# A hybrid decoder layer on eight cores: an earlier load of x, identity products at the head, a low-rank step moved

## What was changed

x of tile 4 is loaded when the block ag0 has landed, no longer when ag1 has. On TensorE the low rank of tile 2 goes behind the first v0 block, and the gates and low ranks after it move by one place; ScalarE's `decays_q(0)` and `decays_k(0)` move ahead in its order. TensorE multiplies the identity by itself 14, 2 and 5 times, into the accumulator `po`, which is unused then.

```diff
-    uses += [..., ("hT", 3), ("lr", 2)]
-    uses += [("v0", 0), ("gl", 2), ("lr", 3), ("v0", 1), ("gl", 3), ("v0", 2), ("v0", 3)]
+    uses += [..., ("hT", 3)]
+    uses += [("v0", 0), ("lr", 2), ("v0", 1), ("gl", 2), ("lr", 3), ("v0", 2), ("gl", 3), ("v0", 3)]
...
         sy.wait_ge(s_Q, 2)
         sy.wait_ge(s_wTb, 1)
-        sy.wait_ge(ld_w["ag1"], 16)
+        sy.wait_ge(ld_w["ag0"], 16)
         load_xn(G)
...
+        def keep_running(n):
+            for i in range(n):
+                te.matmul(po[:, 0:128], lhsT=identb[:, :], rhs=identb[:, :], start=True, stop=True)
...
         gate(0)
+        keep_running(14)
         low_rank(1)
         transposed_h(2)
+        keep_running(2)
         gate(1)
         transposed_h(3)
+        keep_running(5)
+        by_token("v0", 0)
         low_rank(2)
-        by_token("v0", 0)
+        by_token("v0", 1)
         gate(2)
         low_rank(3)
-        by_token("v0", 1)
+        by_token("v0", 2)
         gate(3)
-        by_token("v0", 2)
         by_token("v0", 3)
...
         copy_v(0, 0)
+        decays_q(0)
         copy_lr(3)
         log_decay(2)
         copy_v(0, 1)
-        decays_q(0)
+        decays_k(0)
         copy_v(0, 2)
         log_decay(3)
-        decays_k(0)
         copy_v(0, 3)
```

More of the change, by code:

```diff
@@ L56, in list_of_uses @@
     uses = []
-    uses += [("Bs", 0), ("hT", 0), ("Bs", 1), ("lr", 0), ("hT", 1), ("gl", 0), ("lr", 1), ("hT", 2), ("gl", 1), ("hT", 3), ("lr", 2)]
-    uses += [("v0", 0), ("gl", 2), ("lr", 3), ("v0", 1), ("gl", 3), ("v0", 2), ("v0", 3)]
+    uses += [("Bs", 0), ("hT", 0), ("Bs", 1), ("lr", 0), ("hT", 1), ("gl", 0), ("lr", 1), ("hT", 2), ("gl", 1), ("hT", 3)]
+    uses += [("v0", 0), ("lr", 2), ("v0", 1), ("gl", 2), ("lr", 3), ("v0", 2), ("gl", 3), ("v0", 3)]
     uses += [("q", 0), ("q", 1), ("q", 2), ("q", 3), ("k", 0), ("k", 1), ("kdT", 0), ("sc", 0), ("k", 2), ("v1", 0), ("kdT", 1), ("sc", 1),
```

## What the kernel has to compute

```python
def hybrid_layer(x, pre_g, w_in, w_a2, b_a2, ...):
    h = rmsnorm(x, pre_g)
    z = h @ w_in            # a_u a_v a_gate (1024 each), b_q b_k (512 each), b_v b_gate (1024 each), b_lr (16)
    a_out = chunked_sgu(gelu(a_u), gelu(a_v), ...) * silu(a_gate)      # 128 x 128 causal mixing per chunk
    log_a = log_sigmoid(b_lr @ w_a2 + b_a2) / 16
    o = gla_chunked(b_q, b_k, b_v, log_a)                              # gated linear attention, a running state
    b_out = rmsnorm(o, b_norm_g) * silu(b_gate)
    y = concat(a_out, b_out) @ w_out
    return x + rmsnorm(y, post_g)
```

## The kernel as it stood

| | us |
|---|---|
| median of 3 runs (531.21 to 531.56) | 531.49 |
| the profiled execution, its own time | 531.98 |
| its span, slowest core (cores 528.6 to 530.9) | 530.9 |
| TensorE busy with matmuls, slowest core | 508.8 (96%) |
| VectorE / ScalarE / GpSimd busy | 282.0 / 295.9 / 254.5 |

### One profiled run, no edit

The page is one execution under the profiler, slowest core; times in us unless marked ns, Lnnn a source line. Parts: engine busy times, 40 slices in busy tenths (PEclk is TensorE's granted clock), DMA queues, the critical chain, the costliest instruction groups (busy, mean ns, idle before and its releaser), DMA issues.

```text
span 530.9 us, 13535 instructions; the slowest of 8 cores (528.6 to 530.9 us)
## 1 busy us (share of the span) xinstructions
PE 508.8 (96%) x5092; PEld 342.2 (64%) x5092; DVE 282.0 (53%) x582; ACT 295.9 (56%) x581; POOL 254.5 (48%) x262
## 2 busy tenths in 40 slices
PE   3799999799999999999999999999999999999995
PEld 1486567687456667585767658476775857676672
DVE  3647486154234547374564647464463746646362
ACT  3664664456432755556475656637565564656461
POOL 5690152357633545536354553625455363536441
PEclk9999999989999999999999999999999999999999
DMA  7999999973252322322332231242223113312011
GB/s 193 173 170 168 183 168 171 188 128 116 94 167 89 100 62 90 50 82 61 70 101 62 91 79 54 61 86 84 60 90 81 61 54 69 101 21 95 17 41 41
DMA packets 42082, 51.40 MB, mean 97 GB/s; under 512 B 31201, under 2 KB 31329, under 8 KB 42018
## 3 DMA queue, kind: packets, MB, share of 16 engines
q1 hardware_dynamic: 36546, 31.74, 21.9%
q0 software_dynamic: 4896, 18.38, 20.4%
q10 hardware_dynamic: 576, 0.40, 0.2%
HBM read 51.73 MB, written 8.39 MB: 113 GB/s over the span
## 4 chain that ended last, share of the span: by engine, by line
PE 83%; DVE 5%; DMA 5%; issue 2%; ACT 2%; POOL 2%; another core or an unknown queue 1%; DVEq 0%; ACTq 0%; POOLq 0%; SPq 0%
PE pb L393 28%; PE pb L382 27%; PE po L498 18%; DMA xn<-x 2%; DMA wreg<-x 2%; PE pb L441 1%; PE pb L473 1%; PE po L462 1%; PE po L457 1%; DMA boT<-bo 1%; PE pb L428 1%; POOL edk L1176 1%; PE pb L406 1%; PE pb L515 1%
## 5 line engine op out<-in xcount | busy, mean ns | idle before, releaser
L393 PE MATMUL pb<-hT,wi_ag 128*128 128x128 bf16 x1024 | 61.5, 222 | 3.0 <-ACT vg L709 3.0
L393 PEld LDWEIGHTS pb<-hT,wi_ag 128*128 128x128 bf16 x1024 | 59.9, 99 | 3.3 <-issue 3.1
L393 PE MATMUL pb<-hT,wi_au 128*128 128x128 bf16 x1024 | 59.9, 219 | 0.0
L382 PE MATMUL pb<-wi_v,hT 128*128 128x512 bf16 x256 | 59.8, 386 | 0.0
L393 PEld LDWEIGHTS pb<-hT,wi_au 128*128 128x128 bf16 x1024 | 58.2, 98 | 1.8 <-issue 0.6
L382 PE MATMUL pb<-wi_bg,hT 128*128 128x512 bf16 x256 | 58.2, 379 | 0.0
L382 PE MATMUL pb<-wi_av,hT 128*128 128x512 bf16 x256 | 58.0, 379 | 0.0
L1213 POOL TENSOR_TENSOR xr<-xr,t 128x1024 f32<-128x1024 f32 x15 | 35.2, 2350 | 38.0 <-DVE t L1009 38.0
L1176 POOL TENSOR_TENSOR edk<-cs 128x256 f32<-128x256 f32 (+1 forms) x44 | 40.3, 948 | 25.9 <-DVE cs L898 25.9
L1199 POOL TENSOR_TENSOR usg<-usg,t 128x1024 f32<-128x1024 f32 x13 | 30.7, 2359 | 34.0 <-DVE t L973 34.0
L498 PE MATMUL po<-wreg,boT 128*128 128x512 bf16 x192 | 45.4, 379 | 0.9 <-DVE boT L954 0.9
(11 more groups left out here) (198 smaller groups left out, 958.5 us busy)
## 6 DMA issues: line engine op xcount, KB each, us to landing
xr<-x SPq DMA_DIRECT2D x16, 512.0 KB, 4.3
out<-xr SPq DMA_DIRECT2D x15, 512.0 KB, 2.7
xn<-x SPq DMA_DIRECT2D x12, 512.0 KB, 5.0
wreg<-w_out POOLq DMA_DIRECT2D x2, 2048.0 KB, 31.7
wi_v<-w_in POOLq DMA_DIRECT2D x2, 1024.0 KB, 19.1
wi_bg<-w_in POOLq DMA_DIRECT2D x2, 1024.0 KB, 29.1
wi_av<-w_in POOLq DMA_DIRECT2D x2, 1024.0 KB, 39.6
wi_au<-w_in POOLq DMA_DIRECT2D x2, 1024.0 KB, 48.0
```

The source lines that it names most:

```text
L382: ins = te.matmul(pt[:, :], lhsT=hT[:, c, :], rhs=wi[what][:, c, :], start=(c == 0), stop=(c == 7))
L393: ins = te.matmul(pt[:, j * 128:(j + 1) * 128], lhsT=wi[what][:, c, j * 128:(j + 1) * 128], rhs=hT[:, c, :], start=(c == 0), stop=(c == 7))
```

## Timing with the edit

Change in run time: -1.1%.

The changed kernel takes 525.81 us (median of 4 runs, 525.72 to 526.32) against 531.52 us (4 runs, 531.21 to 531.85): a ratio of 0.9893, 95% interval 0.9878 to 0.9908, so 5.7 us less. The forecast was 527.2 us, range 525.0 to 529.8. Medians here leave out the few executions in which cores of a die ran at a lower granted clock and took 577 to 621 us.

A forecast was written before the change was run, and what follows sets the result against it. TensorE was taken to bound the kernel where the change acts, except at the head and the load of x for tile 4. Sum: -1.4 - 5.1 + 2.2 = -4.3 us, so 527.2 us, range 525.0 to 529.8.

The forecast's parts named there:

- the idle time: TensorE idling behind ScalarE's late gelu, which waits for x of tile 4: 2.95 us, claimed to go.
- the slow matmuls behind it: The next 64 TensorE matmuls take 5.33 us instead of 3.74; the 1.59 us was claimed to go.
- the transpose's wait: The transpose of tile 4 on TensorE waits 0.56 us more; claimed to go with the earlier load.
- a wait of 2.2 us: New TensorE wait for ag1, landing at about 94.3 instead of 92.0 us because x shares the DMA engines.
- this wait eats the head's gain: The new wait for ag1, about 2.2 us, was claimed to eat the head's gain and some more.
- the head gains 1.4 us: At the first v0 block, identity products fill TensorE's idle pieces, bringing full pace before v0: 3.28 - 1.90 = 1.4 us.
- The way to the other side: Tile 3's low rank copied behind a decay awaiting GpSimd, TensorE idling and slowing: near 532.8 us; slower given 0.05.
- the transfers behind have slack: Transfers behind x and ag1 (w_out) were claimed to have slack; no term in the sum.

The follow-up runs named there:

- half the weights: Changed kernel, and kernel before with only x's load moved, both without loads of v1, bg1, av1, au1, ag1: 526.3 us and 527.6 us.

## Afterwards

### Why the prediction was right, and where it missed

The main cause of the 5.7 us is that x of tile 4 lands about 6 us earlier. With that one line changed alone the kernel took 526.82 us, ratio 0.9902 of the 0.9893 that the whole change gives. The traces show the mechanism: from ScalarE's square of that x (it starts when x has landed) to the transpose of tile 4 on TensorE no core of any kernel traced takes less than 9.06 us or more than 9.75, and from the transpose to the end it is 418.1 to 419.2 us. In the mean of the cores the square moved from 101.9 to 96.2 us and the transpose from 111.0 to 105.4. With x that early, the landing of ag1 comes level with it: on five cores of the changed kernel the transpose follows the square by the bare 9.06 us, on the other three, with the slowest, TensorE arrives up to 0.7 us later, 12.83 us behind the landing of ag1.

The prediction's steps:

- That the earlier load takes away the idle time, the slow matmuls behind it and the transpose's wait, 2.95 + 1.59 + 0.56 = 5.1 us: right. All three are gone on the slowest core, and the transpose is 5.6 us earlier. The three terms are less separate than the sum makes them. On two cores of the kernel before the granted clock stayed at 1.00 behind the idle stretch (0.81 or lower on the six others from 102.8 to 112 us), though they had idled as long (3.17 and 3.05 us; the six others 2.60 to 3.96). So their 64 matmuls were not slow; they waited 2.1 us at the transpose instead. One landing had set all of it. The Trainium skill, "TensorE: Matmul & The Clock Gate", section "What's actually happening", gives the engine two states, 1.2 GHz as the default when idle and 2.4 GHz when busy. The traces agree with the two paces: 64 matmuls took 5.33 us behind the idle stretch, on a core where the clock fell, and 3.74 without it.

- That ag1, now sharing the DMA engines with x, lands 2.3 us late and costs a wait of 2.2 us: there, but mis-sized; it measured 1.08 us on the slowest core and 0.5 to 0.8 on five others. This is the step that failed. With 1.08 in place of 2.2 the sum gives 5.4 us less instead of 4.3; the transpose of the slowest core came 5.6 us earlier. The step priced the bytes of x at the rate of the weights. The queues of the changed kernel's slowest core show another price (packets, MB, share of the time of the 16 engines; q1 is SyncE's queue with x, q0 GpSimd's with the weights), first from 85.8 to 93.2 us, where ag1 lands, then from 85.8 to 96.3, where x has landed:

```profile
q0 software_dynamic: 268, 1.03, 90.1%
q1 hardware_dynamic: 84, 0.34, 13.3%
...
q0 software_dynamic: 380, 1.49, 89.1%
q1 hardware_dynamic: 144, 0.52, 14.2%
```

  All of x took 14.2% of 10.5 us, or 1.5 us of the engines, where the step put 2.8; and 1.0 us of it (13.3% of 7.4) lay ahead of the landing of ag1, the rest behind. An estimate from these rows is thus that ag1 came 1.0 us late, in line with the wait of 1.08. Why a byte of x takes so much less time than one of the weights, which are cast to bf16 on their way, no run here shows. The Trainium skill, "DMA: Bandwidth & Descriptors", section "SWDGE vs HWDGE vs iDMA", says that a DMA engine takes turns between the internal queues that GpSimd's transfers and SyncE's go through. The trace agrees once x is under way: from 90 to 93 us the engines moved 76 packets of SyncE's queue and 81 of GpSimd's.

- That this wait eats the head's gain: half right. With the load of ag1 left out altogether the kernel took 526.0 us, the same as with it, since TensorE then waited 0.3 to 1.7 us at the transpose for x itself. And with the earlier load of x alone, under the old head, the wait for ag1 is there on four cores, up to 1.1 us. What holds the head's gain back is the transfers in general, x and ag1, which land when they do whatever TensorE has gained. With x behind ag1 as before, the changed head alone took 531.92 us, ratio 1.0003: nothing. Only where neither landing binds does TensorE's own work set the time: on six of 24 cores with the earlier x and the old head, on none with the changed head. Beside the earlier x the changed head is worth 0.5 us by the ratios, without the load of ag1 0.8, and with half the weights, where x's issue follows TensorE, 1.2. Each pair's intervals overlap, so none of the three is clear of noise, though all point one way. In the mean of the cores traced the transpose of tile 4 came 0.4 us earlier, 0.4 later and 0.1 later with the changed head, so a gain there is not shown.

- That the head gains 1.4 us: a size read off one core. The first v0 block took 3.28 us on the slowest core of before, but 1.92 to 3.28 over the eight; changed, 1.89 on every core whose eight matmuls are all in the trace. Some of that goes into a new wait ahead of v0, for its weights on most cores (0.4 to 1.1 us). The q products start 0.6 us earlier in the mean and 0.85 on the latest core. Between the slowest cores of the two traces it is 1.4 (30.08 to 28.66), but these are different cores in different executions: that the sum fits them so well with 1.4 in it is in part luck. That the pace is full before v0 is shown (eight transposes 1.03 us, then 0.71, just ahead of it); the products of the identity without the moved low rank were not tried, so which of the two does it stays open.

- The way to the other side, TensorE idling at the head behind ScalarE's new order and losing its pace, did not come: from the identity products to the q products the slowest core shows waits of 0.33 and 0.77 us, the longer one put down to ScalarE (`wreg`) and ahead of v0, and the blocks behind them ran at full pace (1.90 us for eight).

- That the transfers behind have slack: right. In the trace of the changed kernel's slowest core TensorE waits for no transfer behind ag1.

### What to carry to other kernels

Where every engine's program is fixed in order, one late transfer can pin all that follows: look for a span from a landing to a later step that is nearly the same on every core and in every variant, and move the landing. In this kernel a gain ahead of such a landing was worth nothing until the landing moved with it, so time the parts singly and together. And read a term off all the cores, not off the slowest alone, when the sum is to be of the whole kernel.

### What the runs showed of the hardware that was not expected

- In the kernel before, the granted clock's reading stands at 1.00 through the head, from 14 to 24 us, although eight 128x512 matmuls took 3.28 us there and 1.90 behind. At the head the durations tell the pace; around 107 us, where the reading fell to 0.78, both do.
- The same share of the DMA engines' time moved more bytes with x in flight: 210 to 220 GB/s with x and weights against 171 with weights alone, at a busy share of 0.99 to 1.05 in all of them. In the whole of the kernel before, SyncE's queue moved 31.74 MB in 21.9% of the engines' time and GpSimd's 18.38 MB in 20.4%. The rise begins only some 4 to 5 us behind the issue of x: from 92 to 97 us of the kernel before it was still 171. x of 512 KB landed 9.8 to 10.9 us after its issue in the kernel before, 10.4 to 11.1 in the changed one and up to 12.4 with half the weights.
- Nearly the same idle time left the clock at either level: in the kernel before two cores kept 1.00 behind 3.05 and 3.17 us of idle time, and a third fell behind 2.60 (0.81 in the mean from 102.8 to 112 us).
